# A hybrid attention and delta-rule layer: the second read of x behind the triangular levels, added by GpSimd

## The edit

The four reads of x are taken out of the weight queue. They come behind all weights, once the last matmul of p1 is done, as two times four reads of 256 KB (a half of the columns each) into the first half of the gate tile, where a read of the second half waits for the add of the first half of that row tile. VectorE copies p0 and p1 to x_sb in place of adding them to x; GpSimd adds x in eight steps plus_x: two behind onorm 0, two behind onorm 1, four behind mixT 3; VectorE's adds of out0 and out1 wait for them.

```diff
--- before.py
+++ after.py
@@ -245,11 +245,13 @@
         piece(1)
     piece(len(pieces))
     plan.extend([("uw", 0, "u"), ("uw", 1, "w"), ("uw", 1, "u"), ("kv", 0)])
-    plan.extend([("uw", 2, "w"), ("o", 0), ("ws", 1), ("onorm", 0), ("uw", 2, "u")])
-    plan.extend([("kv", 1), ("uw", 3, "w"), ("o", 1), ("oscale", 0), ("ws", 2), ("onorm", 1), ("uw", 3, "u")])
+    plan.extend([("uw", 2, "w"), ("o", 0), ("ws", 1), ("onorm", 0), ("uw", 2, "u"), ("plus_x", 0, 0), ("plus_x", 0, 1)])
+    plan.extend([("kv", 1), ("uw", 3, "w"), ("o", 1), ("oscale", 0), ("ws", 2), ("onorm", 1), ("uw", 3, "u"),
+                 ("plus_x", 0, 2), ("plus_x", 0, 3)])
     plan.extend([("kv", 2), ("oscale", 1), ("mixT", 0), ("o", 2), ("ws", 3), ("onorm", 2), ("mixT", 1),
                  ("tile", 0), ("o", 3), ("onorm", 3), ("oscale", 2), ("mixT", 2), ("tile", 1), ("oscale", 3),
                  ("tile", 2), ("mixT", 3)])
+    plan.extend([("plus_x", 1, t) for t in range(NT)])
     last = len(UNITS) - 2
     plan.extend([("part", last, 0), ("tile", 3)] + [("part", last, j) for j in (1, 2, 3)])
     for j in range(4):
@@ -380,6 +382,8 @@
 
         mask_words = gate[:, 0, 0:MASKED * B32]
 
+        x_re = gate[:, :, 0:GW]
+
         spot = [0]
 
         def part(words):
@@ -459,7 +463,8 @@
         ln_loaded = sem("ln_loaded")
         masks_cast = sem("masks_cast")
         rows_loaded, par_loaded, masks_loaded = sem("rows_loaded"), sem("par_loaded"), sem("masks_loaded")
-        x_again = sem("x_again")
+        x_again = [sem(f"x_again{n}") for n in range(2)]
+        x_added = sem("x_added")
         stored = sem("stored")
         hi_ready, lo_ready, w_used = sem("hi_ready"), sem("lo_ready"), sem("w_used")
         in_hi_ready = sem("in_hi_ready")
@@ -568,14 +573,6 @@
                     sp.dma_start(consts[:, :], c_f32[:, 0:2 * P + B32]).then_inc(const_loaded, 16)
             for u, (name, ks) in enumerate(UNITS):
                 r = u % RAW_RING
-                if (name, ks[0]) == ("out1", KT // 2):
-
-                    wait_full(sp, ("kk", NT - 1, 1))
-                    sp.wait_ge(qe_done, NT - 1)
-                    for t in range(NT):
-                        if t:
-                            wait_full(sp, (("Z", 1, 0), ("U", 1, 0), ("Z", 2, 0))[t - 1])
-                        sp.dma_start(x_sb[:, t, :], xs[:, t, :]).then_inc(x_again, 16)
                 if u >= RAW_RING:
 
                     sp.wait_ge(hi_ready, u - RAW_RING + 1)
@@ -603,6 +600,13 @@
                 if u == RAW_RING - 1:
                     sp.dma_start(mask_words, c_f32[:, 2 * P + B32:]).then_inc(masks_loaded, 16)
             os_ = out.rearrange("b (t p) d -> p (b t) d", p=P)
+            sp.wait_ge(mix_lo_ready, NT)
+            wait_full(sp, ("p1", NT - 1))
+            for n in range(2):
+                for t in range(NT):
+                    if n:
+                        sp.wait_ge(x_added, t + 1)
+                    sp.dma_start(x_re[:, t, :], xs[:, t, n * GW:(n + 1) * GW]).then_inc(x_again[n], 16)
             for n in range(2):
                 for t in range(NT):
                     wait_out(sp, (f"out{n}", t))
@@ -1467,12 +1471,16 @@
                     key = a if kind == "add" else ("out0", a[0])
                     group, j = key
                     n = int(group[-1])
-                    dve.wait_ge(x_again, 16 * NT)
                     wait_full(dve, key)
-                    if group[0] == "o":
-                        wait_out(dve, (f"p{n}", j))
                     y = x_sb[:, j, n * GW:(n + 1) * GW]
-                    nc.vector.tensor_tensor(y, at_bank(key)[:, :], y, ALU.add).then_inc(free(key), 1)
+                    if group[0] == "p":
+
+                        wait_full(dve, ("kk", NT - 1, 1))
+                        dve.wait_ge(qe_done, NT - 1)
+                        nc.vector.tensor_copy(y, at_bank(key)[:, :]).then_inc(free(key), 1)
+                    else:
+                        dve.wait_ge(x_added, n * NT + j + 1)
+                        nc.vector.tensor_tensor(y, at_bank(key)[:, :], y, ALU.add).then_inc(free(key), 1)
 
 
         @block.gpsimd
@@ -1574,6 +1582,13 @@
                     p = prob[:, i % 2, 0:(i // AH + 1) * P]
                     pool.wait_ge(r_ready, i + 1)
                     nc.gpsimd.tensor_scalar(p, p, p_sum[:, i:i + 1], None, ALU.mult).then_inc(prob_normed, 1)
+                elif kind == "plus_x":
+
+                    n, t = a
+                    pool.wait_ge(x_again[n], 16 * NT)
+                    wait_out(pool, (f"p{n}", t))
+                    y = x_sb[:, t, n * GW:(n + 1) * GW]
+                    nc.gpsimd.tensor_tensor(y, y, x_re[:, t, :], ALU.add).then_inc(x_added, 1)
                 elif kind == "mixC":
                     k = a[0]
                     pool.wait_ge(mix_hi_ready, k + 1)
```

## The computation

```python
hn = rms_norm(h, ln_w[layer])
proj = hn @ w_in[layer]
(aq, ak, av, ag, iq, ik, iw, dq, dk, dv, dz, db, da) = jnp.split(proj, split_points, axis=-1)
...
o_a = dsa_sparse_attention(q_a, k_a, v_a, q_i, k_i, w_i).reshape(B, L, ATT_WIDTH)
o_a = o_a * jax.nn.silu(ag)
...
o_d = chunk_gated_delta_rule(q_d, k_d, v_d, beta, g)
o_d = rms_norm(o_d, dn_norm_w[layer]) * jax.nn.silu(dz.reshape(B, L, DN_HEADS, DN_HEAD_DIM))
o_d = o_d.reshape(B, L, DN_WIDTH)

mix = jnp.concatenate([o_a, o_d], axis=-1)
h = h + mix @ w_out[layer]
```

## The kernel as it stood

| | before |
|---|---|
| time, median of 3 runs (lowest to highest) | 391.31 us (388.79 to 392.37) |
| profiled execution: its time / its span | 391.15 us / 389.4 us |
| TensorE matmul busy | 372.1 us (96%) |
| TensorE weight load busy | 297.7 us (76%) |
| VectorE busy | 246.0 us (63%) |
| GpSimd busy | 203.6 us (52%) |
| ScalarE busy | 188.2 us (48%) |
| mean granted TensorE clock, share of full | 0.990 |
| chain that ended last | PE 62%, DVE 14%, issue 11%, POOL 5%, ACT 4%, DMA 2% |

### Its profile

One profiled execution on the slowest core, in us unless ns is written; L12 is line 12 of the kernel. 1 busy time (PEld: TensorE's weight loads), 2 busy tenths in 40 slices (PEclk: granted clock), 3 DMA queues, 4 the chain that ended last, 5 costly groups with the idle time before them and its releaser, 6 DMA issues.

```text
span 389.4 us, 8012 instructions
## 1 busy us (share of the span) xinstructions
PE 372.1 (96%) x3082; PEld 297.7 (76%) x3082; DVE 246.0 (63%) x542; ACT 188.2 (48%) x370; POOL 203.6 (52%) x177
## 2 busy tenths in 40 slices
PE   8899999999999999999899999999997878999996
PEld 7589776688877777777577777888785666899875
DVE  1824344899997887999997658787862144145432
ACT  5844444744446236235834694396575123434410
POOL 2558333279098535665656676776679422202510
PEclk9999999999999999999989999999999899999999
DMA  8562411113113321121321211131125410000022
GB/s 262 193 206 68 149 56 56 54 54 108 56 55 109 87 76 56 54 57 53 100 64 55 57 54 56 54 109 55 54 56 194 138 58 3 2 2 2 27 82 108
DMA packets 17205, 30.53 MB, mean 78 GB/s; under 512 B 3416, under 2 KB 3856, under 8 KB 17168
## 3 DMA queue, kind: packets, MB, share of 16 engines
q1 hardware_dynamic: 17168, 30.02, 24.9%
HBM read 27.92 MB, written 2.10 MB: 77 GB/s over the span
## 4 chain that ended last, share of the span: by engine, by line
PE 62%; DVE 14%; issue 11%; POOL 5%; ACT 4%; DMA 2%; SPq 1%; DVEq 0%; ACTq 0%; POOLq 0%
PE bank L656 37%; PE bank L675 6%; POOL w_lo L1488 4%; DVE arena L1343 3%; PE bank L619 3%; PE bank L765 3%; PE bank L746 2%; PE bank L782 2%; DMA arena<-in_x 2%; PE bank L882 2%; PE bank L862 1%; DVE arena L1341 1%; ACT arena L945 1%; DVE arena L1250 1%; PE bank L827 1%
## 5 line engine op out<-in xcount | busy, mean ns | idle before, releaser
L1488 POOL TENSOR_TENSOR w_lo<-w_raw,w_hi 128x512 fp32r<-128x512 f32 (+1 forms) x89 | 120.8, 1378 | 72.7 <-ACT w_hi L940 72.5
L945 ACT ACTIVATE arena<-bank 128x512 f32<-128x512 f32 (+4 forms) x91 | 45.5, 538 | 82.4 <-PE bank L619 35.6
L656 PE MATMUL bank<-in_hi,w_hi 128*128 128x512 f32 (+2 forms) x168 | 66.3, 395 | 0.9 <-ACT arena L945 0.6
L656 PE MATMUL bank<-w_hi,in_hi 128*128 128x512 f32 x160 | 66.1, 413 | 1.0 <-ACT gate L945 0.4
L656 PE MATMUL bank<-in_hi,w_lo 128*128 128x512 f32 (+2 forms) x168 | 64.1, 382 | 0.0
L656 PE MATMUL bank<-in_lo,w_hi 128*128 128x512 f32 (+2 forms) x168 | 64.0, 381 | 0.1
L656 PE MATMUL bank<-w_hi,in_lo 128*128 128x512 f32 x160 | 63.0, 394 | 0.0
L656 PE MATMUL bank<-w_lo,in_hi 128*128 128x512 f32 x160 | 62.9, 393 | 0.0
L1576 POOL TENSOR_SCALAR arena<-arena,small 128x128 f32<-128x128 f32 (+3 forms) x32 | 35.1, 1109 | 48.8 <-DVE small L1326 48.8
L940 ACT ACTIVATE w_hi<-w_raw 128x1024 fp32r<-128x1024 f32 (+1 forms) x45 | 47.0, 1049 | 24.8 <-PE bank L656 20.7
L1343 DVE SCALAR_TENSOR_TENSOR arena<-arena,cols 128x512 f32<-128x512 f32 x36 | 41.9, 1164 | 1.3
(11 more groups left out here) (180 smaller groups left out, 561.4 us busy)
## 6 DMA issues: line engine op xcount, KB each, us to landing
w_raw<-in_w_in SPq DMA_DIRECT2D x36, 512.0 KB, 3.6
arena<-in_x SPq DMA_DIRECT2D x8, 512.0 KB, 5.1
w_raw<-in_w_out SPq DMA_DIRECT2D x8, 512.0 KB, 3.7
out<-arena SPq DMA_DIRECT2D x8, 256.0 KB, 2.0
w_raw<-in_w_in SPq DMA_DIRECT2D x1, 288.0 KB, 6.7
consts<-constants SPq DMA_DIRECT2D x1, 144.0 KB, 4.5
gate<-constants SPq DMA_DIRECT2D x1, 80.0 KB, 5.9
dnw<-in_dn_norm_w SPq DMA_DIRECT2D x1, 64.0 KB, 5.4
```

The lines of the kernel that those rows point to most:

```text
L656: ins = nc.tensor.matmul(dst, a, b, start=(k == k_tiles(name)[0] and m == 0), stop=(k == k_tiles(name)[-1] and m == 2))
L945: nc.scalar.activation(dst, at_bank(key)[:, :] if src is None else src, func, **kw).then_inc(free(key), 1)
L1488: nc.gpsimd.tensor_tensor(w_lo[:, u % SPLIT_RING, c], w_raw[:, u % RAW_RING, c], w_hi[:, u % SPLIT_RING, c].bitcast(F32), ALU.subtract).th ...
```

## A guess before measuring

TensorE was taken to set the pace around the triangular levels, the waits running along its matmuls. With 2.3 us gained from the stall and nothing added at the end, the forecast was 389.0 us, range 386.2 to 391.8.

## On the chip

Run time went down by 0.79%.

| | before | after |
|---|---|---|
| time, median of 22 executions (lowest to highest) | 391.36 us (388.79 to 392.65) | 387.67 us (386.04 to 391.70) |
| profiled execution: its time / its span | 391.15 / 389.4 us | 386.69 / 385.0 us |
| TensorE matmul busy | 372.1 us (96%) | 368.8 us (96%) |
| GpSimd busy | 203.6 us (52%) | 213.4 us (55%) |
| VectorE busy | 246.0 us (63%) | 247.0 us (64%) |

The ratio after to before is 0.9921, 95% interval 0.990 to 0.9943: between 2.2 and 3.9 us are gone, 3.1 by the ratio itself and 3.7 by the two medians. The profiled execution of the kernel after, 386.69 us, is one of its faster ones.

A forecast was written before the change was run, and what follows sets the result against it.

The forecast's parts named there:

- the stall is code held up by the reads of x: Level's small matmuls (line 827): TensorE's 3.06 us issue stall is code arriving late behind a read of x; moving reads removes it.
- it was the third read, the one released by the end of U 1, that did it: Triangular levels: third 512 KB read, released at about 297.6, lands at about 303 after 5.5 us, just as the stall ends.
- The sum of 2.3 us: Level's small matmuls: the 3.06 us stall goes, a pause of about 0.7 us may stay; estimate 2.3 us gained.
- the weights of out1, now read earlier, might cause a pause of their own: Triangular levels: weights that stood behind x load earlier and may cause a pause like the others', about 0.7 us.
- nothing is added at the end: After p1: x there by about 350 to 352; two GpSimd adds, 2.6 us, fit gaps of 4.23 and 3.77 us.
- the way to the other side: Chunk stage: new reads stall TensorE's code, first half lands late; 3 us return with 2 to 4 more, 394 us.

## Review

### Why the prediction was right in direction and short in its sum

The main cause of the measured gain: in the kernel before, TensorE stood for 3.06 us in the middle of the small matmuls of level 2, because a 16 KB packet of its code came late while reads of x kept all DMA engines full (405 GB/s), and the stand also dropped its granted clock, so that the twelve matmuls behind took 4.36 us. With the reads moved away the pause is 1.15 us and the twelve take 2.96 us: 1.91 and 1.40 us, 3.31 together, of which 3.18 arrive at the end of the levels. The medians are 3.7 us apart, the ratio of 0.9921 stands for 3.1 us, and its interval for 2.2 to 3.9. So the kernel got faster, as forecast, and 387.67 us lies in the range of 386.2 to 391.8 that was given. With the four reads put back at their old place, and everything else of the change kept, the kernel took 391.39 us, as before.

- **That the stall is code held up by the reads of x**: it held. The old waits of the queue without the reads left the time at 387.78 us, so the order of the weights was not it. In six kernels TensorE went on 2.2 to 2.75 us behind the packet of code, wherever the packet fell. The trace does not name the engine that the packet was for. That it was TensorE's own is read from this distance and from the count: the queue brings 25 such packets in the whole execution, one to 247 of TensorE's 6164 matmuls and weight loads, while VectorE, ScalarE and GpSimd together have 1089 counted instructions. What held the packet is open: it may have stood in line, or have been asked for late. The Trainium skill, in "Runtime: NRT & Kernel Launch", section "Instruction fetch mechanics", says that code is refilled in blocks of 256 instructions by a queue of the sequencer's own, and that this is mostly hidden. The size agrees (25 packets, 0.41 MB). The hiding does not hold at the levels, where 128 records of small matmuls ran in 1.29 us with their weight loads beside them, and a pause of 0.3 to 1.5 us stays at most levels even without the reads.
- **That it was the third read, the one released by the end of U 1, that did it**: wrong. I matched a median landing time of 5.5 us with the end of the stall; the third read itself took 6.7 us and landed at 304.3, when TensorE had gone on at 302.91. Put back alone it gave 389.21 us, with a pause of 1.48 us and no lower clock in the profiled execution, one of the two fastest of ten; the first and second alone, issued behind the weights of out0, gave the whole 3.35 us and 391.25 us. So the third is neither needed nor enough for the whole; whether alone it costs a part is open. What counts, as far as is shown, was issued well ahead of the packet, and not what landed as the stall ended. That the wrong read was named cost the forecast nothing, and that is luck: the change moved all four.
- **The sum of 2.3 us**: mis-sized, for one term too few. The pause itself was put at 3.06 less some 0.7 us; it became 1.15, so this term was 1.91 and not about 2.3. The clock was not in the sum at all, though the twelve matmuls behind the stall took 4.36 us in the trace of the kernel before, at 0.55 of the clock. The two errors together, 1.40 us more and 0.4 less, make 1.0 us of the 1.3 between the forecast 389.0 and 387.67 us; the last 0.3 are not accounted for, and are less than what the interval of the ratio leaves open. With TensorE made to wait for products of VectorE, a stand of 3.32 us with no read of x near it slowed the same matmuls to 4.53 us and gave 391.84 us; behind a stand of 5.20 us they took 5.22 us while the DMA queues moved nothing. So the stand lowers the clock, not the traffic. The Trainium skill, in "TensorE: Matmul & The Clock Gate", section "What's actually happening", says that throttled is the default and activity releases it; the stretch at 0.55 behind the stall agrees.
- **That the weights of out1, now read earlier, might cause a pause of their own**: none is seen. The other pauses of the levels came to 3.45 us before and 3.46 after.
- **That nothing is added at the end**: it held, with the numbers named. The chunk stage took TensorE 17.22 us before and 17.24 after; GpSimd's adds took 1.25 us each, and the tighter of the two gaps kept 1.27 us where 1.2 had been forecast. The first half of x had landed by 347.71 us, where the first add began without a wait; each read of 256 KB took 3.1 us (median).
- **That the new reads would stall the code in the chunk stage**, the way to the other side: it did not happen, with 126 GB/s beside TensorE there. Its matmuls in that stage take 0.9 us for eight, so the instructions of one packet last far longer than in a level, and the trace of the kernel after has packets of code at 338.0, 353.2 and 371.0 us, where from 302 to 328 us they came 3.4 to 4.3 us apart. So none was due while the first half of x was read, from 339.4 to 344.9 us, and the one at 353.2, beside the second half, left no gap in TensorE. That this spacing is why was not tried.

### What to carry to other kernels

An issue pause in a chain of waits is worth a look at the DMA queues a few microseconds ahead of it: find the packet of code, see what was queued ahead, and try the bulk transfer in a stretch whose instructions are long. When a pause of TensorE is priced, read the matmuls behind it as well: here twelve of them at the lower clock cost 1.40 us on top of 1.91. A transfer that lands as a stall ends is not by that its cause, and a median of four landing times is not the time of one of them.

### What the runs showed of the hardware

- Pauses of 1.15, 1.43 and 1.48 us in the middle of a level left the granted clock at 1.00 in the profiled executions; pauses of 3.06 to 3.36 us dropped it to 0.52 to 0.72 over the 3 us that follow. The mean over a whole execution shows it too: of 25 executions of the kernel before none had a mean granted clock above 0.996, while nine of 22 of the kernel after had 0.999 or 1.000, eight of them under 387 us. The other thirteen had 0.987 to 0.996; where in them the clock fell is not shown.
- VectorE's products of 128x512 with both inputs in SBUF took 0.70 us when GpSimd was idle and 1.65 us while GpSimd made its subtractions and products; GpSimd's product of that shape took 1.71 us beside them, against 1.28. The Trainium skill, in "SBUF — State Buffer", section "Who interferes with whom", says that a VectorE instruction with two SBUF inputs contends with a GpSimd instruction that reads SBUF, which agrees. In the change itself VectorE's adds read PSUM for one input, and its operations beside GpSimd's adds kept their times (1.12 us for four products of 128x128, before and after).
